# A decoder trunk on one core: where a unit's projection products stand among the turns of its probability groups

### What is the reference?

```python
q, z, gl = jnp.split(h @ w_in, [HD, HD + N_BRANCH * HD], axis=-1)     # projections, b_project
...
logits = jnp.einsum('nqgrd,nlgd->ngrql', q, k).astype(jnp.float32) * ATTN_SCALE + t5_bias(table, dist)
p = masked_softmax(logits, valid, sink)
return jnp.einsum('ngrql,nlgd->nqgrd', p.astype(v.dtype), v)
...
mix = jnp.sum(jax.nn.sigmoid(gl)[..., None] * ob * jax.nn.silu(z), axis=2)   # ob: cmp, sel, win
return x + gate * (mix.reshape(n, t, HD) @ w_out)
```

### Which lines change?

In the second mixer, for units of "sel" and "win" with more than one group and not followed by a "cmp" unit, the fill is emitted after the turns and evictions of all the unit's groups (and after the two pv of a unit with four groups) instead of after the first group's. The first two units of a pair, which emit their fill early, are as before. The order changes on TensorE, and on ScalarE, where the first eviction step of a finished third (the tanh, or the copy) now stands behind the evictions of all groups.

```diff
@@ -242,7 +242,8 @@
         if nxt and not to_cmp and not early_fill:
             for x in nxt["parts"]:
                 emit("ex", x)
-        if not early_fill:
+        behind = phase == "b" and un["b"] != "cmp" and not to_cmp and len(gs) > 1
+        if not early_fill and not behind:
             fill(here)
         leaving = [fl for fl, k0, k1, end in here if end]
         if un["b"] == "cmp":
@@ -259,6 +260,8 @@
             if len(gs) == 4 and a == 1:
                 emit("pv", gs[0])
                 emit("pv", gs[1])
+        if not early_fill and behind:
+            fill(here)
         if to_cmp:
             for fl in leaving:
                 emit("fe", fl)
```

### What did one profiled run look like?

The page is one execution under the profiler, slowest core; times in us unless marked ns, Lnnn a source line. Parts: engine busy times, 40 slices in busy tenths (PEclk is TensorE's granted clock), DMA queues, the critical chain, the costliest instruction groups (busy, mean ns, idle before and its releaser), DMA issues.

```text
span 1623.9 us, 31919 instructions
## 1 busy us (share of the span) xinstructions
PE 1545.4 (95%) x11930; PEld 1418.4 (87%) x11930; DVE 920.5 (57%) x2453; ACT 614.7 (38%) x1358; POOL 486.9 (30%) x294
## 2 busy tenths in 40 slices
PE   3999999998899999899999999999999999997997
PEld 1789899997899999799999999999999999986897
DVE  5634544555737244565755556555565565668465
ACT  4433333344117153224444344343443434444113
POOL 2221422224901533382121212212122121159570
PEclk8999999999999989899999999999999999999999
DMA  9333333333513255101120311201010010133832
GB/s 337 120 119 111 111 111 111 111 111 130 201 53 87 93 157 143 53 27 37 30 62 17 93 37 30 81 21 43 24 43 27 24 43 24 30 110 96 280 117 105
DMA packets 82738, 144.64 MB, mean 89 GB/s; under 512 B 19186, under 2 KB 54290, under 8 KB 82290
## 3 DMA queue, kind: packets, MB, share of 16 engines
q1 hardware_dynamic: 69354, 128.11, 24.2%
q10 hardware_dynamic: 10288, 8.46, 1.6%
q0 software_dynamic: 2944, 6.04, 1.3%
HBM read 128.44 MB, written 19.35 MB: 91 GB/s over the span
## 4 chain that ended last, share of the span: by engine, by line
PE 89%; DVE 4%; ACT 2%; SPq 2%; issue 2%; DMA 1%; POOL 0%; DVEq 0%; ACTq 0%
PE PS L1086 17%; PE PS L1088 16%; PE PS L1087 16%; PE PS L1372 10%; PE PS L1385 10%; PE PS L1352 5%; PE PS L1353 5%; PE PS L1517 2%; PE PS L1362 2%; PE PS L1314 1%; PE PS L1381 1%; PE PS L1334 1%; ACT PT L1756 1%; SPq L644 1%; PE PS L1321 1%
## 5 line engine op out<-in xcount | busy, mean ns | idle before, releaser
L1086 PE MATMUL PS<-HT_r,WR_r 128*128 128x344 f32 x1296 | 430.4, 332 | 2.5 <-POOL WR_r L712 2.0
L1087 PE MATMUL PS<-XT_r,WR_r 128*128 128x344 f32 x1296 | 415.6, 321 | 0.0
L1088 PE MATMUL PS<-HT_r,WR_r 128*128 128x344 f32 x1296 | 415.5, 321 | 0.0
L710 POOL TENSOR_TENSOR WR_r<-WR,ONE 128x1024 fp32r<-128x1024 f32 x58 | 115.5, 1991 | 932.1 <-DMA WR<-w_b 595.5
L1748 ACT ACTIVATE PB<-PB,NM 128x257 f32<-128x257 f32 (+9 forms) x384 | 248.8, 650 | 138.3 <-DVE NM L2164 138.1
L1086 PEld LDWEIGHTS PS<-HT_r,WR_r 128*128 128x128 f32 x1296 | 245.8, 190 | 4.8 <-issue 3.9
L1087 PEld LDWEIGHTS PS<-XT_r,WR_r 128*128 128x128 f32 x1296 | 245.8, 190 | 0.0
L1088 PEld LDWEIGHTS PS<-HT_r,WR_r 128*128 128x128 f32 x1296 | 245.4, 189 | 0.0
L2177 DVE COPY PT<-PS 128x256 f32<-128x256 f32 (+2 forms) x192 | 121.5, 633 | 203.0 <-PE PS L1372 202.9
L1372 PE MATMUL PS<-CST,PB 128*128 128x128 f32 (+1 forms) x1360 | 210.8, 281 | 5.0 <-ACT PT L1756 3.0
L1756 ACT ACTIVATE PT<-PS 128x512 f32<-128x512 f32 (+2 forms) x192 | 104.2, 543 | 286.3 <-PE PS L1372 286.2
(11 more groups left out here) (332 smaller groups left out, 2451.4 us busy)
## 6 DMA issues: line engine op xcount, KB each, us to landing
WR<-w_ada SPq DMA_DIRECT2D x64, 512.0 KB, 5.4
WR<-w_b SPq DMA_DIRECT2D x32, 512.0 KB, 3.3
WR<-w_a SPq DMA_DIRECT2D x16, 512.0 KB, 4.5
STR<-scratch SPq DMA_DIRECT2D x128, 48.0 KB, 1.9
XT<-x SPq DMA_DIRECT2D x8, 516.0 KB, 6.8
HT<-x SPq DMA_DIRECT2D x8, 516.0 KB, 7.6
HT<-x_mid SPq DMA_DIRECT2D x8, 516.0 KB, 5.2
STR<-scratch SPq DMA_DIRECT2D x128, 32.0 KB, 1.9
```

The costliest lines, as they stand in the source:

```text
L1086: pe.matmul(out, hw[:, k, :], high, start=(k == 0), stop=False)
L1087: pe.matmul(out, hw[:, k, :], low, start=False, stop=False)
L1088: return pe.matmul(out, lw[:, k, :], high, start=False, stop=(k == NC - 1))
```

### What were the times without the change?

| | |
|---|---|
| median of 3 runs | 1626.4 us |
| the profiled execution, its time | 1625.92 us |
| its span | 1623.9 us |
| TensorE busy | 1545.4 us (95%) |
| VectorE busy | 920.5 us (57%) |
| ScalarE busy | 614.7 us (38%) |
| GpSimd busy | 486.9 us (30%) |
| share of TensorE in the chain that ended last | 89% |
| transposes of groups (line 1372) | 1360 instructions, 210.8 us busy |

### What happened to the run time?

The edit cost 1.7% of the run time.

The kernel took 1653.98 us (median of 4 runs, 1649.06 to 1657.28) against 1626.22 us before (median of 4, 1623.24 to 1626.48): a ratio of 1.0173, 95% interval 1.0148 to 1.0198, which is 27.8 us more, with an interval of 24 to 32 us. The kernel is slower, by a little under 2%.

A forecast was written before the change was run, and what follows sets the result against it. The prediction took TensorE to bound the loop. Its sum, 7 pairs x (5 x 0.55 + 2 x 0.68) = 28.8 us added with no credit, led to 1655 us, range 1645 to 1662.

The forecast's parts named there:

- TensorE bounds the loop and there is no work to save: Second mixer's loop: TensorE busy 79.53 of 80 us, almost no wait to remove; anything put between its instructions lengthens the kernel.
- Which units pay, and how often: Seven units per pair with three or four groups, in seven pairs: five lose 0.55 us, two 0.68; two-group units lose nothing.
- That the last pair shows the order to come: Last head pair, without products: ten transposes take 1.54 us including 0.25 us waiting for ScalarE, 0.55 us more than elsewhere.
- I see no credit: Loop: no gain offsets the loss, since the next unit's exponentials and evictions, now covered by products, were hidden already.
- The rival: Loop: products before the next scores close all small gaps, about 3.5 us of waits; near 1622 us; chance of faster 0.03.

### Why was the prediction right, and where its sum was off?

**The main cause.** The third turn of a unit goes into the PSUM bank of the first and must wait until that has been evicted. Before the change the products stood between them and covered the eviction; behind all turns they don't. In one such unit of three turns ("sel" block 4 of the seventh pair) the third turn started 1.35 us after the first, of which the eight transposes ahead of it need 0.79 us. With the products put behind the second turn instead, later than before but ahead of the third turn, the kernel took 1625.70 us against 1626.79 us of the kernel before. With the change applied only to units with two turns it took 1625.47 us. With only ScalarE's order changed and the products where they had been it took 1626.09 us. And with the first eviction cut to half its columns the loop gave back 11.5 of 24.5 us. So the 49 units with a third turn, which now waits in the open for the first eviction, make the whole 24.5 us that the loop grew by.

**TensorE bounds the loop and there is no work to save: right.** It was busy for 79.5 of 80 us of the loop, the instruction counts are the same after, and the stall of TensorE went into the kernel's time.

**Which units pay, and how often: right.** The forecast was seven units per pair, five behind ScalarE and two behind VectorE, in seven pairs. The trace after has 36 more waits on ScalarE (35 of them forecast) and 14 on VectorE. Units with two groups were said to lose nothing, and they lose nothing: 103.6 us per pair with them alone.

**That the last pair shows the order to come: right for the wait.** The forecast read the cost of a third turn from the last head pair, which has hardly any products and so already ran the new order. It had run turns without products before the change, with waits of 0.25 us (ScalarE) and 0.35 us (VectorE); the other pairs show exactly these now.

**That nothing is gained elsewhere ("I see no credit"): wrong, and with it the size of the sum.** The forecast was 7 x (5 x 0.55 + 2 x 0.68) = 28.8 us for the loop, and the loop grew by 24.5 us, 3.5 us in a middle pair instead of 4.1. I took the loss from the transposes alone, up to the first scores. The scores behind them also changed: behind products they took 1.71 us until the values' products (1373.21 to 1374.92), behind transposes 1.80 us (1355.52 to 1357.32). First the kernel after, then the kernel before:

```profile
1373.21 0.40 PE L1355 MATMUL PS<-KD_r,QT_r 128*128 128x512 f32 x1
...
1374.92 1.31 PE L1388 MATMUL PS<-PT,VT 128*64 128x128 f32 x20
```

```profile
1355.52 0.48 PE L1352 MATMUL PS<-KD_r,QT_r 128*128 128x512 f32 x1
...
1357.32 1.31 PE L1385 MATMUL PS<-PT,VT 128*64 128x128 f32 x20
```

Over the whole unit, from the first turn to the values' products, it is 4.77 us before and 5.22 us after, a loss of 0.45 us and not of 0.55. In the next unit, "sel" block 5, where VectorE evicts first, it is 0.56 us (5.77 instead of 5.21), not 0.68; there the forecast had also read the 1.17 us of before 0.03 us too short (it is 1.20), from a weight load's start. Per pair, six of the seven units now have their products directly ahead of scores, so 6 x 0.09 = 0.54 us a pair is this, and the misread start 2 x 0.03 = 0.06 us; together they bring the forecast of 4.11 us a pair to 3.51, and 3.46 was measured. The last pair, from which the cost was read, has no products there and could not show it.

**The kernel's time: 1655 us forecast, 1653.98 us measured, and closer than the sum deserves.** The loop accounts for 24.5 us; the medians differ by 27.8 us. Both lie in the interval of 24 to 32 us, and single executions of the kernel before, timed beside the experiments, ranged from 1620 to 1633 us, so the remaining 3 us were not traced to the change. The profiled execution after lost 2.3 us in one stretch behind the loop at a lower granted clock (last section), which comes in kernels without the added waits too. That the total came out nearer than the loop is luck. Executions with a like mean granted clock differ by a little less than the medians: at 0.980 or more, 12 executions of the kernel before averaged 1624.1 us and the one of the kernel after took 1649.1 us; below that, 14 of the kernel before averaged 1628.5 us and the three of the kernel after 1655.1 us, so 25.0 and 26.6 us (few runs, and not timed side by side).

**The rival** (products just before the scores would cover the other engines so well that small gaps close) did not happen: the loop had almost no gaps to close, 4.9 us of waits in 720 us (the forecast's 3.5 us were those of 555 us of it). The waits of the turns of the attention's output, which have a line of their own, were 2.8 us in 6 waits before and after.

### What carries over to other kernels?

Work of the bounding engine that stands between two uses of the same buffer is a cover for the buffer's release: before moving it, count the buffers in rotation and compare the distance between two uses with the release (here 0.79 us between the first and the third turn, against 1.35 us of turn, eviction and hand-over). A stage of the same kernel that already runs in the new order, such as a last iteration without filler, is a good place to read the cost; read it from start to start over the whole unit, up to the next thing that is the same in both. If filler must come late, one slot before the first reuse of a buffer is late enough: here the cost was nil (1625.70 us against 1626.79 us).

### What did the runs show of the hardware that was not expected?

**Printed waits show only a part of a short stall.** The waits of the turns grew by 13.9 us, the loop by 24.5 us; with the half eviction they didn't grow at all and the loop by 13.0 us. A stream of 128-column fp32 transposes starts one every 0.1 us while each is printed with 0.27 to 0.48 us, so a stall of up to the difference leaves no gap. The rest of the stall is printed as busy time. The loop before and after, in windows (us, busy us and count of TensorE, its weight loads, VectorE, ScalarE and GpSimd, clock, DMA):

```profile
692.40:1412.30 719.90, 715.02 (x5849) 660.91 (x5849) 425.25 (x1226) 295.77 (x702) 147.45 (x67) 1.00 0.14 39
688.40:1432.90 744.50, 725.73 (x5850) 661.22 (x5849) 428.34 (x1227) 295.69 (x704) 148.71 (x67) 1.00 0.13 37
```

TensorE's busy time grew by 10.7 us with the same instructions, its idle time by 13.9 us, and the two together are the 24.6 us of the windows. The Trainium skill, TensorE: Matmul & The Clock Gate, section "Step-by-step: what each phase is for", says that the drain of one matmul overlaps the next one's start in a stream, and that only an isolated one shows it in full. The trace agrees: eight transposes in a row took 0.79 us from start to start, about 0.1 us each, and none was printed with less than 0.27 us.

**The clock fell behind one wait of 2 us, in five of six traces.** Behind the loop every kernel has the same wait of 2.0 us for VectorE. Here is the kernel after:

```profile
1512.49 0.69 PE L1355 MATMUL PS<-KD_r,QT_r 128*128 128x384 f32 x1 [1.99 <-DVE NM L2167]
1512.98 0.52 PE L1356 MATMUL PS<-KD_r,QT_r 128*128 128x384 f32 x1
```

In the kernel before the same two took 0.44 and 0.34 us behind the same 1.99 us. The windows view gives the 20 us around it a granted clock of 0.83 after and 1.00 before, so part of them ran at the lower level of 1.2 GHz, and from the first of these scores to those of the next unit it took 5.9 us (1512.49 to 1518.42), where it took 3.7 us before (1491.91 to 1495.57). The traces of the kernels with the products behind the second turn, with ScalarE's order alone and with the shorter eviction show the same slow scores (0.69 us for the first). With only the units of two groups changed, these scores ran at full speed (0.45 us) and the ten transposes behind them did not:

```profile
1489.59 0.45 PE L1355 MATMUL PS<-KD_r,QT_r 128*128 128x384 f32 x1 [1.99 <-DVE NM L2167]
...
1491.94 2.59 PE L1375 MATMUL PS<-CST,PB 128*128 128x128 f32 x10
1494.18 0.64 PE L1355 MATMUL PS<-KD_r,QT_r 128*128 128x384 f32 x1
```

They took 2.24 us to the next scores, where they took 1.63 us before (1493.94 to 1495.57). The whole stretch was 4.6 to 5.9 us long in these five traces, 0.9 to 2.3 us longer than before. Three of the five kernels took no longer than the kernel before by their medians, so this is no visible part of the change's cost. With one trace of each kernel, no run here tells what decides where or whether the clock falls.
